# An eight-core retention and attention encoder: head 3's factor behind its outputs, layer 1 without GpSimd, nine split slots, and half of the attention's heads normalised on ScalarE

**Profiler page.** The page is one execution under the profiler, slowest core; times in us unless marked ns, Lnnn a source line. Parts: engine busy times, 40 slices in busy tenths (PEclk is TensorE's granted clock), DMA queues, the critical chain, the costliest instruction groups (busy, mean ns, idle before and its releaser), DMA issues.

```text
span 1034.2 us, 13494 instructions; the slowest of 8 cores (1017.6 to 1034.2 us)
## 1 busy us (share of the span) xinstructions
PE 988.4 (96%) x5488; PEld 955.5 (92%) x5488; DVE 577.5 (56%) x802; ACT 479.0 (46%) x683; POOL 52.7 (5%) x35
## 2 busy tenths in 40 slices
PE   7999999999999999979998899999999998798997
PEld 7999999999999999979987899999999997677876
DVE  5755455465545545453456465554333375977886
ACT  5744334344433445243344354442232255667775
POOL 0400000000000000000000000000000002502200
PEclk9878888999999999989998999999999998999999
DMA  9423332233432342333322244444444367327995
GB/s 277 131 82 122 102 122 68 75 103 115 131 100 64 103 132 93 102 122 102 123 82 61 82 124 143 128 134 125 130 133 124 102 215 233 110 96 245 321 324 195
DMA packets 37933, 138.99 MB, mean 134 GB/s; under 512 B 4720, under 2 KB 4848, under 8 KB 37360
## 3 DMA queue, kind: packets, MB, share of 16 engines
q1 hardware_dynamic: 37584, 137.59, 42.6%
q10 hardware_dynamic: 288, 0.54, 0.2%
HBM read 137.59 MB, written 0.52 MB: 134 GB/s over the span
## 4 chain that ended last, share of the span: by engine, by line
PE 87%; DVE 7%; ACT 3%; DMA 2%; issue 1%; SPq 0%; POOL 0%; DVEq 0%; ACTq 0%; POOLq 0%
PE bank L619 28%; PE bank L621 28%; PE bank L620 28%; DMA x_rest_in<-in_x_rest 2%; DVE w_cut_lo L1287 1%; ACT w_cut_hi L1028 1%; DVE s_t L1547 1%; PE bank L739 1%; DVE s_t L1532 1%; PE bank L636 1%; PE bank L712 1%; DVE w_cut_late_lo L1287 0%; ACT s_t L1190 0%; DVE y L1451 0%; DVE x_res L1456 0%
## 5 line engine op out<-in xcount | busy, mean ns | idle before, releaser
L1287 DVE TENSOR_TENSOR w_cut_lo<-w_raw,w_cut_hi 128x1024 fp32r<-128x1024 f32 x182 | 223.2, 1230 | 193.9 <-ACT w_cut_hi L1028 193.7
L1028 ACT ACTIVATE w_cut_hi<-w_raw 128x1024 fp32r<-128x1024 f32 x182 | 190.8, 1053 | 126.8 <-PE bank L621 114.1
L619 PE MATMUL bank<-hT_hi,w_cut_hi 128*128 128x384 f32 x267 | 91.0, 341 | 4.0 <-DVE tmp L1489 3.3
L619 PE MATMUL bank<-aT_hi,w_cut_hi 128*128 128x384 f32 x256 | 89.3, 349 | 5.5 <-DVE aT_lo L1287 5.5
L619 PE MATMUL bank<-h_win_hi,w_cut_hi 128*128 128x384 f32 x256 | 90.9, 355 | 2.7 <-DVE h_win_lo L1288 2.2
L621 PE MATMUL bank<-hT_hi,w_cut_lo 128*128 128x384 f32 x267 | 90.3, 338 | 0.0
L620 PE MATMUL bank<-hT_lo,w_cut_hi 128*128 128x384 f32 x267 | 90.3, 338 | 0.0
L621 PE MATMUL bank<-h_win_hi,w_cut_lo 128*128 128x384 f32 x256 | 89.8, 351 | 0.0
L620 PE MATMUL bank<-h_win_lo,w_cut_hi 128*128 128x384 f32 x256 | 89.7, 351 | 0.0
L620 PE MATMUL bank<-aT_lo,w_cut_hi 128*128 128x384 f32 x256 | 88.8, 347 | 0.0
L621 PE MATMUL bank<-aT_hi,w_cut_lo 128*128 128x384 f32 x256 | 88.8, 347 | 0.0
(11 more groups left out here) (247 smaller groups left out, 2216.1 us busy)
## 6 DMA issues: line engine op xcount, KB each, us to landing
w_raw<-in_w_units SPq DMA_DIRECT2D x167, 512.0 KB, 3.8
w_late<-in_w_units SPq DMA_DIRECT2D x45, 512.0 KB, 7.6
w_raw<-in_x_units SPq DMA_DIRECT2D x32, 512.0 KB, 3.7
x_rest_in<-in_x_rest SPq DMA_DIRECT2D x2, 1280.0 KB, 14.2
y<-in_x_win SPq DMA_DIRECT2D x4, 384.0 KB, 8.0
dist<-in_dist SPq DMA_DIRECT2D x1, 1536.0 KB, 20.9
x_res<-in_x_win SPq DMA_DIRECT2D x1, 1536.0 KB, 8.5
q_scale<-in_q_scale SPq DMA_DIRECT2D x1, 512.0 KB, 10.2
```

The lines of the kernel that those rows point to most:

```text
L619: pe.matmul(dst, stat[0], mov[0], start=first, stop=False)
L1028: act.activation(unit(u, slice(None))[0], raw(u), ACT.Copy).then_inc(unit_hi, 1)
L1287: return dve.tensor_tensor(dst, src, hi.bitcast(f32), ALU.subtract)
```

**Starting point.**

| | us |
|---|---|
| measured, median of 3 | 1033.17 (1030.34 to 1111.15) |
| the profiled execution | 1036.02 |
| its span, slowest core (core 5) | 1034.2 |
| spans of the eight cores | 1017.6 to 1034.2 |
| TensorE busy | 988.4 (96%) |
| VectorE busy | 577.5 (56%) |
| ScalarE busy | 479.0 (46%) |
| GpSimd busy | 52.7 (5%) |

**Computes.**

```python
def retention_mixer(h, w_in, w_out, log_decay_fwd, log_decay_bwd):      # layer 0, 4 heads, chunked scan
    q, k, v, g = split(h @ w_in)                  # dk 256, dv 512; k scaled by 256 ** -0.5
    o = retention(q, k, v, fwd) + flip(retention(flip(q), flip(k), flip(v), bwd, strict=True))
    o = o * lax.rsqrt(jnp.mean(o * o, axis=-1, keepdims=True) + EPS)     # per head and token
    return (jax.nn.silu(g) * o) @ w_out

def windowed_gqa_mixer(h, w_in, w_out, sink):     # layer 1: 16 heads of 64, 4 key heads, |t-s| <= 128
    scores = q @ k.T * (64 ** -0.5) - slopes * dist            # outside the window: NEG_INF
    probs = jax.nn.softmax(jnp.concatenate([scores, sink_col], axis=-1), axis=-1)[..., :-1]
    return (probs @ v).reshape(B, S, nq) @ w_out

def squared_relu_mlp(h, w_up, w_down):            # 1024 -> 4096 -> 1024
    a = jax.nn.relu(h @ w_up)
    return (a * a) @ w_down

def reference(...):                               # x is 1 x 1024 x 1024, float32
    for layer in range(2):
        h = rms_norm(x, g_pre_mix[layer])
        h = retention_mixer(h, ...) if layer == 0 else windowed_gqa_mixer(h, ...)
        x = x + rms_norm(h, g_post_mix[layer])
        h = squared_relu_mlp(rms_norm(x, g_pre_mlp[layer]), w_up[layer], w_down[layer])
        x = x + rms_norm(h, g_post_mlp[layer])
    return x
```

**Patch.**

- Head 3 of the retention: all four gates are projected ahead of the outputs, the mix is rounded without the per-token factor, and the factor (`R`, now between the outputs) multiplies each output as VectorE takes it out of PSUM. Outputs 0 to 7 of that head so take a multiplication by the row and an addition, where an addition alone stood.
- GpSimd does nothing in layer 1: VectorE makes the `lo` of all units, the gain ahead of the last MLP is folded into the splits of `UP1`, and ScalarE squares the hidden values (four buffers for two).
- Splits of weights have two more slots (nine in layer 1, six ahead of it), the splits around the norms are placed elsewhere, and small column sums share a bank with another job.
- Four `UP` jobs run together behind the post norm, not three and a late one.
- The attention's row extremum is taken as a minimum of negated scores, so that no negation follows. Of each group of four heads VectorE multiplies two by the inverse sum and ScalarE the other two.

The diff, cut to its core:

```diff
-LATE_RAW, LATE_WS = 5, 3
+LATE_RAW, LATE_WS, WS_BEHIND = 5, 3, 2
...
-        if more:
-            gate(h, 3 if first else 2)
+        gate(h, 3 if first else 2)
         for c in range(KT):
             job(("X", h, c), ("X", h, c))
         if first:
@@ -96,31 +95,31 @@
         for dt in range(4):
             job(("V", h, dt), ("V", h, dt))
 
-        if more:
-            job(("Q", h + 1, int(first)), ("Q", h + 1, int(first)))
+        if not more:
+            break
+        job(("Q", h + 1, int(first)), ("Q", h + 1, int(first)))
         job(("R", "col", h))
         if first:
             keys(h + 1, 0, 0)
-        elif more:
+        else:
             job(("Q", h + 1, 1), ("Q", h + 1, 1))
-        else:
-            gate(h, 2)
         job(("R", "row", h))
-        if not more:
-            gate(h, 3)
-        if more:
-            keys(h + 1, 0, *range(1 if first else 0, 3))
+        keys(h + 1, 0, *range(1 if first else 0, 3))
         for k in range(KT):
             job(("O", h, k), ("O", h, k // 2))
-        if more:
-            keys(h + 1, 1)
+        keys(h + 1, 1)
+    gate(RH - 1, 3)
+    for k in range(KT):
+        job(("O", RH - 1, k), ("O", RH - 1, k // 2))
+        if k in (1, 2):
+            job(("R", ("col", "row")[k - 1], RH - 1))
...
     norm("N1post")
-    for f in range(5):
+    for f in range(4):
         job(("UP", f), ("UP", f))
     job(("N1", "col"))
-    job(("UP", 5), ("UP", 5))
+    job(("UP", 4), ("UP", 4))
     job(("N1", "row"))
-    for f in range(6, FB):
+    for f in range(5, FB):
...
-    job(("N2", "col"))
+    norm("N2")
     attn_queries(0)
-    job(("N2", "row"))
     attn_queries(1)
...
+FREE_FROM = [None] * WS + [("X", RH - 2, KT - 1)] * WS_BEHIND + [("DOWN", KT - 1)] * LATE_WS
+CUT_SLOT, CUT_BEFORE = [], []
+users, since = [None] * len(FREE_FROM), [-1 if job is None else JOB[job] + 1 for job in FREE_FROM]
+for u in range(len(UNITS)):
+    slot = since.index(min(since))
+    CUT_SLOT.append(slot)
+    CUT_BEFORE.append(users[slot])
+    users[slot], since[slot] = u, LAST_JOB[u] + (READS[LAST_JOB[u]].index(u) + 1) / len(READS[LAST_JOB[u]])
...
+INSIDE = {(2, 3): ("AQ", 0, 1), (2, 6): ("AQ", 0, 2)}
...
+          ("UP", 5): (("N1post", "col"), True), ("UP", 6): (("N1", "col"), True), ("UP", 7): (("UP", 0), True),
+          ("UP", 8): (("UP", 2), True),
+          ("AQ", 0, 1): (("N2post", "row"), True), ("AQ", 0, 2): (("N2post", "row"), True),
+          ("AQ", 0, 3): (("N2post", "row"), True), ("AQ", 1, 0): (("N2", "col"), True),
+          ("AQ", 1, 1): (("N2", "col"), True), ("AQ", 1, 2): (("N2", "row"), True), ("AQ", 1, 3): (("AQ", 0), False),
+          **{("AO", b): (("AQ", 1), True) for b in range(4)},
           **{("AO", b): (("QT", 1), True) for b in range(4, 7)},
-          **{("UP1", 0, c): (("AO", 1), True) for c in range(4, 7)}}
-LATER = {("X", 0, 0): (("S", 0, 2), True), ("X", 0, 1): (("S", 0, 5), True)}
+          **{("UP1", 0, c): (("AO", 1), True) for c in range(4, 9)}}
+LATER = {("X", 0, 0): (("S", 0, 2), True), ("X", 0, 1): (("S", 0, 5), True), ("UP", 3): (("O", RH - 1, 7), True),
+         ("UP", 4): (("N1post", "row"), True), ("UP", 5): (("N1post", "row"), True)}
+
+SHARES = {("R", "col", RH - 1): ("O", RH - 1, 1), ("N0", "col"): ("G", 0, 0), ("N1", "col"): ("UP", 3),
+          ("N2", "col"): ("AV", 2)}
+BANK, BEFORE, last_on = [], [], [[] for _ in range(BANKS)]
...
-            for u in GPSIMD_UNITS:
-                pool.wait_ge(unit_hi, u + 1)
-                hi, lo = unit(u, slice(None))
-                pool.tensor_tensor(lo, raw(u), hi.bitcast(f32), ALU.subtract).then_inc(unit_cut_too, 1)
-
-            pool.wait_ge(late_params, 32)
-            for half in range(2):
-                read_out(pool, JOB["XT", half])
-            pool.tensor_tensor(x_gain[:, :], x_tok[:, :], gain_pre[:, :], ALU.mult).then_inc(gains_mixed, 1)
-            pool.wait_ge(gains_mixed, 1)
-            pool.tensor_tensor(gain_pre[:, :], gain_pre[:, :], gain_post[:, :], ALU.mult).then_inc(gains_mixed, 1)
-
-            for half in range(2):
-                cols = part(half, HALF)
-                read_out(pool, JOB["AO", half])
-                pool.tensor_tensor(ff_sq[:, half, :], ff_sq[:, half, :], gain_post[:, cols], ALU.mult) \
-                    .then_inc(y_gained, 1)
-                pool.wait_ge(y_gained, half + 1)
-                pool.tensor_tensor(x_tok[:, cols], x_tok[:, cols], ff_sq[:, half, :], ALU.add).then_inc(x1_ready, 1)
-
-            pool.wait_ge(x1_ready, 2)
-            for i in range(8):
-                read_out(pool, JOB["UP1", i // 2, i % 2])
-                if i >= 2:
-                    job_ended(pool, JOB["T1", (i - 2) // 2, i % 2])
-                pool.tensor_tensor(ff_sq[:, i % 2, :], ff_r[:, i % 2, :], ff_r[:, i % 2, :], ALU.mult) \
-                    .then_inc(sq1_ready, 1)
...
+                    pe.wait_ge(p_ready, GROUP // 2 * (g + 1))
+                    pe.wait_ge(p_ready_too, GROUP // 2 * (g + 1))
...
-                act.activation(unit(u, slice(None))[0], raw(u), ACT.Copy).then_inc(unit_hi, 1)
+                scale = unit_gain(u)
+                act.activation(unit(u, slice(None))[0], raw(u), ACT.Copy, scale=1.0 if scale is None else scale) \
+                   .then_inc(unit_hi, 1)
...
-                act.wait_ge(max_ready, GROUP * g + j + 1)
+                read_out(act, n)
                 s = s_t[g][:, j, :]
-                act.activation(s, s, ACT.Exp, bias=nmax[:, g, j:j + 1], accum_out=row_sum[:, g, j:j + 1]) \
+                act.activation(s, s, ACT.Exp, bias=smin[:, g, j:j + 1], scale=-1.0, accum_out=row_sum[:, g, j:j + 1]) \
                    .then_inc(exp_ready, 1)
+                if g and j == (1 if g == 1 else GROUP - 1):
+                    scale_probs(g - 1)
+
+            def scale_probs(g):
+
+                act.wait_ge(inv_ready, g + 1)
+                for j in range(GROUP // 2, GROUP):
+                    p = s_t[g][:, j, 1:1 + WIN]
+                    act.activation(p, p, ACT.Copy, scale=row_inv[:, g, j:j + 1]).then_inc(p_ready_too, 1)
 
             def turn_probs(n, g, b):
                 if b == 0 and g >= 2:
                     job_ended(act, JOB["PV", g - 2])
                 round_bank(n, pT[g % 2][0][:, b, :], HALF)
+                if (g, b) == (1, 2):
+                    scale_probs(AG - 1)
...
-                act.wait_ge(x1_ready, 2)
+                act.wait_ge(h1_ready, 2)
                 step(act.activation(ff_r[:, :, :].rearrange("p a t -> p (a t)"), x_tok[:, :], ACT.Square,
                                     accum_out=sum_x))
                 token_root(sd_x, sum_x)
@@ -1240,12 +1233,16 @@
                 if i == 0:
                     residual_root()
                     act.wait_ge(token_inv, 2)
-                if i >= 2:
-                    act.wait_ge(sq1_ready, i - 1)
                 act.activation(ff_r[:, i % 2, :], bank(n)[:, :], ACT.Relu, scale=inv_x) \
-                   .then_inc(evacuated[n % BANKS], 1)
+                   .then_inc(evacuated[BANK[n]], 1)
+                if i >= 4:
+                    job_ended(act, JOB["T1", (i - 4) // 2, i % 2])
+                read_out(act, n)
+                act.activation(ff_sq[:, i % 4, :], ff_r[:, i % 2, :], ACT.Square).then_inc(sq1_ready, 1)
...
-                if u in GPSIMD_UNITS:
-                    return
                 dve.wait_ge(unit_hi, u + 1)
                 hi, lo = unit(u, slice(None))
-                minus(lo, raw(u), hi).then_inc(unit_cut, 1)
+                minus(lo, raw(u), hi, unit_gain(u)).then_inc(unit_cut, 1)
...
             def values(n, h, dt):
                 add_square(dt, "V", h)
-                if h < RH - 1 or dt < 2:
+                if h < RH - 1 or dt < 3:
                     gate_values(n, h, dt)
+                if h == RH - 1 and dt:
+                    mix_rest(h, dt - 1)
 
             def head_norm(n, form, h):
                 if form == "col":
                     return factors(n, factor[:, 0:3])
+                if h == RH - 1:
+                    return read_out(dve, n)
                 job_ended(dve, n)
-                if h == RH - 1:
-                    scale_mix(n, h, 0)
-                    scale_mix(n, h, 1)
-                    mix_rest(h, 0)
-                    gate_values(JOB["V", h, 2], h, 2)
-                    mix_rest(h, 1)
-                    scale_mix(n, h, 2)
-                    return mix_rest(h, 2)
                 for dt in range(5):
                     if dt < 4:
                         scale_mix(n, h, dt)
@@ -1431,14 +1424,19 @@
                         mix_rest(h, dt - 1)
 
             def outputs(n, h, k):
+                job_ended(dve, n)
                 if h == RH - 1:
-                    add_square(k - 1, "y1")
-                job_ended(dve, n)
+
+                    o = tmp[:, k % TMP, :]
+                    dve.tensor_tensor(o, bank(n)[:, 0:WIN], row[:, :], ALU.mult).then_inc(evacuated[BANK[n]], 1)
```

(127 more changed lines are left out.)

209 lines of the change are left out of this document (102 added, 107 removed), and 4 rows, old and new, of the table CUT_AT.

**Predicted.** TensorE was taken to bound the kernel (988.4 of 1034.2 us busy). Gains of 3 + 6 + 3 + 1 = 13 us were discounted to 12, giving 1021 us, 8 times in 10 between 1008 and 1034.

**Outcome.** Run time went down by 1.7%.

The changed kernel takes 1015.1 us (median of 4 runs, 1012.42 to 1015.21) beside 1032.51 us before (median of 4 as well, 1030.34 to 1111.15); the ratio is 0.9832, with a 95% interval of 0.9806 to 0.9858. It is faster by 17.4 us, where 12 us had been forecast.

What follows compares the result with a forecast made beforehand.

Steps and rivals of the forecast that it cites:

- Head 3, forecast 3 us: Head 3's outputs and norm: outputs start without the factor; 3 us of gain, not 8, as the norm still waits.
- 3.7 us of idle time and 4.4 us of low clock: TensorE at 540 to 550 us and 550 to 560 us (clock 0.56), the losses counted for head 3.
- an extra pass of 0.55 us per output: Head 3's eight outputs: each costs VectorE one more pass of about 0.55 us, so it ends some outputs behind.
- The pre-norms, forecast 6 us: Two TensorE waits of 3.3 us on VectorE's first PSUM pass: earlier splits and one more bank save 6 us, clock included.
- The attention, forecast 3 us by ScalarE's half: Attention's normalisation wait of 7.6 us: ScalarE takes eight of sixteen passes, 5.8 us less for VectorE; net gain 3 us.
- The price of 0.73 us for a pass: Attention's normalisation: sixteen passes priced at 0.73 us each, eight of them moved to ScalarE, 5.8 us.
- GpSimd's splits moved to VectorE: Attention: VectorE gets seven splits of 1.3 us, 9.3 us; four near the queries, three right ahead of the scores.
- The last MLP, forecast 1 us gained: Last MLP: ScalarE's eight squares fit its idle time and one 0.8 us wait on GpSimd goes; 1 us gained.
- late splits there as the risk: VectorE splits ahead of scores and the last MLP's first transposes, with head 3's outputs queueing, could give about 1038 us.

**Why the time fell by more than forecast, and where the prediction was wrong.**

The main cause of the measured 17.4 us (1032.5 to 1015.1 us, ratio 0.9832) is the last retention head: from its first score to the first matmul of the MLP the stage fell from 114.3 to 102.0 us, 12.3 us. It has two halves. With the second gate put back behind the X jobs, and all else as changed, undisturbed cores take 1008.2 us where nearly identical kernels with the gate ahead take 1002.6 and 1002.8 us: 5.4 to 5.6 us. The kernel before with that gate alone moved takes 1014.2 us beside 1019.8 us, 5.6 us less. The rest of the stage, some 7 us, goes with the factor that now stands behind the outputs: with the gate put back the stage still takes 106.9 us and not 114.3 us. No run took the two added split slots away, so their part in these 7 us isn't shown; what points to the factor is that the waits, the low clock and the small matmuls of the norm between the first value job and the first output, 5.3 us with the gate alone moved, are gone.

- **Head 3, forecast 3 us, measured 12.3 us: the term that was mis-sized.** The forecast gave 3.7 us of idle time and 4.4 us of low clock between 540 and 560 us to the factor's place. On that core the last output ends at 546 us, so those rows are the post norm behind the outputs, which the change leaves nearly as it was (12.5 us from the last output to the first `UP` before, 12.1 us after). The losses that it does remove lie earlier, and the trace was read only from 540 us on. One half lay at about 450 us: no matmul stood between the last scores and the first X job, so TensorE waited 5.5 us for VectorE's last `aT_lo` and came back with the clock at half for a few microseconds (mean 0.84 from 440 to 450 us); a gate of 4.2 us moved into this gap costs nothing there. It could have been read from the diff, which moves the gate, and from that wait. The other half lay ahead of and between the outputs, where the waits went whole: first value job to last output took 48.6 us and takes 39.3 us, of which 4.2 us is the gate that now stands elsewhere. The cost that the forecast set against this, an extra pass of 0.55 us per output by which VectorE ends behind, was right in kind but too high: TensorE's wait for the post norm's sums is 2.8 us after and 4.2 us before.
- **The pre-norms, forecast 6 us, measured 4.3 us in the `UP` stretch and 4.3 us in that of the attention's projections.** The second figure is 37.1 us before against 32.6 to 33.1 us in the variants whose clock stayed undisturbed there. Both waits of 3.3 us went and a part of the low clock behind them, as forecast; only the size is short. Which edit did it is not settled: with the shared banks undone the `UP` stretch stays 135.5 us, with the early split undone 135.6 us; the four `UP` jobs that now start together were not put back.
- **The attention, forecast 3 us by ScalarE's half, measured 1.1 us, and by another cause.** The price of 0.73 us for a pass was a mean over two kinds: 0.42 us alone, and up to 2.5 us while GpSimd worked on tensors of its own. Four passes that took 6.4 us beside GpSimd take 1.4 us with GpSimd idle. With VectorE normalising all heads the stretch is 1.8 us shorter than with ScalarE's help: ScalarE's order delays its rounding. This step of the prediction fell. The cost in the same sum, GpSimd's splits moved to VectorE, was real, by the traces: five splits of 5.7 us together stand on VectorE ahead of its first pass over scores, so that the first twelve scores take 11.0 us and not 5.4 us, and the first transposed probabilities start 13.7 us behind the first score, 12.9 us before. TensorE's wait of 7.6 us for the normalised probabilities fell to 1.0 us, yet the stage gained 1.1 us, as most of that wait had moved ahead of it. The Trainium skill's "SBUF — State Buffer", section "SBUF: two separate sides", states that VectorE and GpSimd share a port pair, and that a GpSimd instruction and a VectorE one in a two-port performance mode, or with two SBUF inputs, exclude each other: whichever starts first holds the pair for its whole instruction. The trace agrees for the multiplication by a scalar from SBUF to SBUF: 408 ns at best, and 2495 ns at worst beside GpSimd instructions of 2.4 us.
- **The last MLP, forecast 1 us gained, measured 2.6 us lost at its start.** TensorE waits 6.0 us for the rest of the transposed input, 3.4 us before, as the two added slots let two more splits of 1.28 us stand ahead of it on VectorE. With these two behind it the stretch from the last attention output to the first `UP1` is 7.4 us instead of 9.8 us. The forecast did name late splits there as the risk, and gave them no term in the sum. About 1 us comes back behind the first `D1` (52.4 us before, 51.0 us after to the end).
- **Not forecast:** the stages up to head 3's first score take 431.5 to 433.0 us in every variant of the changed kernel, beside 429.4 us before and 430.6 us before with the gate moved. No wait accounts for it. From head 0's first score to head 3's every undisturbed core takes 364.3 to 364.4 us in the two kernels with the old slots, and the medians of the changed ones are 366.1 to 366.7 us. There TensorE's matmuls of 384 columns follow each other more slowly: in the `X` jobs of head 2 every 176.7 ns on about half of the cores, where it was 173.4 ns, and in `DOWN` every 174.2 ns on all, where it was 173.3 ns, which makes `DOWN` 0.7 us longer. That is some 3 us lost in all; the cause stays open.
- **The total.** 12 us forecast against 17.4 us: one term too small by 9 us and one by 2 to 3 us were partly balanced by the attention, the last MLP and the slower matmuls, so the sum came nearer than its parts, and that was luck.

The clock adds noise to both sides. In the timed pair's profiles two cores of before ran from 22 to 180 us at a granted clock of 0.81, and the changed kernel had patches of it, most in the last MLP, where its stretch took 53.3 us and 48.8 us in variants without them. Without any such stretch the median core's span differs by 17.0 us, and the slowest core's time by 15 to 17 us (1023.5 to 1024.8 us beside 1008.0 and 1008.6 us, single runs). So some 2 us of the measured 17.4 us may be the clock's.

**What to carry to other kernels.**

Before costing a moved filler job, find every place where it goes from and comes to, and read the waits there: a job moved into a gap counts once for the gap and once against the place that it leaves. Look at the shortest, median and longest duration of an instruction before its mean is used as a price: a mean of 729 ns hid 418 ns and a neighbour's interference. When a wait vanishes, compare the start of the next stage before and after: a wait of 7.6 us became one of 1.0 us and the stage gained 1.1 us. And a buffer slot more is not free if it lets work stand earlier in the queue of the engine that a critical result is waiting for.

**What the hardware showed that was not expected.**

VectorE's `tensor_scalar` of 128 x 384 float32 from SBUF to SBUF takes 0.42 us alone and up to 2.5 us beside GpSimd's `tensor_tensor`. Even a copy of 128 x 4 took 1.88 us there instead of 0.16 us, and on core 2 of before 6.91 us, beside a row of GpSimd passes of 2.3 us each:

```profile
871.43 6.91 DVE L1527 COPY s_t<-sink 128x4 f32<-128x4 f32 x1
```

It ended at 878.34 us, 0.03 us behind one of these. VectorE's passes out of PSUM (the scores' `s_t<-bank`) kept their 0.6 us beside GpSimd. Splits by VectorE, with two SBUF inputs, are hit as well: 1.22 us alone in the trace of before, and 1.7 to 2.1 us for five that started while a GpSimd pass ran (four squares and one addition).

A granted clock of 0.81 came, in these profiles, as one block of about 160 us on a pair of cores while the others kept 1.0, as stretches of 16 to 94 us on the four cores of one die, or as patches of 6 to 17 us on all eight; a window of core 4 of the kernel with gate 2 behind X, one of such a pair:

```profile
560.00:680.00 120.00, 120.00 (x613) 120.00 (x613) 62.24 (x85) 53.92 (x88) 0.00 (x0) 0.81 0.39 122
```

Its `UP` stretch took 152.4 us there on cores 4 and 5 and 135.6 us on the rest. The Trainium skill's "TensorE: Matmul & The Clock Gate" (section "Seeing it yourself") tells of a peak-current limit that takes a die to 13/16 of the clock when several of its cores run dense matmuls. The level agrees with 0.81; the extent doesn't, as only two of the die's four cores had it here. In the kernel before with its gate moved, all four cores of one die had it, for 93 us near the end.
